# Copying 36 of 64 cache blocks to a bf16 scratch in memory ahead of memory attention

### Which function is being tuned?

```python
def mixer_sublayer(x, ...):          # retention || gated convolution, then w_out
    h = rmsnorm(x, ln_g)
    z = h @ w_in                     # q, k, v, g, bg, cg, hin
    ...

def memory_xattn_sublayer(x, ln_g, w_xq, w_xo, mk, mv):
    B, T, _ = x.shape
    h = rmsnorm(x, ln_g)
    q = (h @ w_xq).reshape(B, T, XA_HEADS, XA_DIM).astype(jnp.float32)
    s = jnp.einsum('bthd,bnhd->bhtn', q, mk.astype(jnp.float32)) * (XA_DIM ** -0.5)
    p = jax.nn.softmax(s, axis=-1)
    o = jnp.einsum('bhtn,bnhd->bthd', p, mv.astype(jnp.float32)).reshape(B, T, D_MODEL)
    return x + o.astype(x.dtype) @ w_xo

# yp: prompt, mk, mv from the memory tokens; ys: sample, mk, mv = cache_mem_k, cache_mem_v (float32)
yp = ffn_sublayer(memory_xattn_sublayer(mixer_sublayer(yp)))
ys = ffn_sublayer(memory_xattn_sublayer(mixer_sublayer(ys)))
```

### What does the change do?

A scratch tensor of 36 blocks in bf16 is added in memory. The first eight blocks (keys) of each head and four of the eight value blocks of the first head are copied there by DMA from the cache, with the cast from float32 to bf16. Fifteen copies follow the norms of input tiles 12 to 16, three to a tile and ahead of the first key weights in GpSimd's program; twenty follow the four blocks of key weights, five to a block, and one comes ahead of the query weights. In memory attention these 36 blocks are loaded from the scratch, the other 28 from the cache as before.

```diff
+    k.cast = nc.dram_tensor("cast", [NCAST, 128, 2048], BF16, kind="Internal").ap()
...
+CASTS = list(range(0, 8)) + list(range(16, 24)) + list(range(32, 40)) + list(range(48, 56)) + list(range(8, 12))
+NCAST = len(CASTS)
...
-        src = k.ck if i < 8 else k.cv
-        pool.dma_start(out=k.ring[:, n % 4, :], in_=src[hd, i % 8]).then_inc(*S["d_c%d" % (n % 4)].tick(n))
+        if n in CASTS:
+            src = k.cast[CASTS.index(n)]
+            pool.wait_ge(*S["d_cast"].total())
+        else:
+            src = (k.ck if i < 8 else k.cv)[hd, i % 8]
+        pool.dma_start(out=k.ring[:, n % 4, :], in_=src).then_inc(*S["d_c%d" % (n % 4)].tick(n))
+
+    def cast(m):
+        hd, i = divmod(CASTS[m], 16)
+        pool.dma_start(out=k.cast[m], in_=(k.ck if i < 8 else k.cv)[hd, i % 8]).then_inc(*S["d_cast"].tick(m))
...
     weights(0, 2)
     pool.wait_ge(*S["d_x3"].at(3))
-    weights(2, k.wq[0])
+    weights(2, k.wk[0])
+    for n in range(12, 17):
+        pool.wait_ge(*S["v_xn"].at(n))
+        for m in range(3 * (n - 12), 3 * (n - 12) + 3):
+            cast(m)
+    for i in range(4):
+        weights(k.wk[i], k.wk[i] + 1)
+        for m in range(15 + 5 * i, min(20 + 5 * i, NCAST)):
+            cast(m)
...
+    for m in range(35, NCAST):
+        cast(m)
     weights(k.wq[0], k.wg[1] + 1)
```

More of the change, by code:

```diff
@@ L79 @@
     "d_norm d_idb d_cst d_mask d_rot d_rotp d_mem d_srp d_sr0 d_sr1 d_sr2 d_so0 d_so1 d_so2 d_mst0 d_mst1 d_mvo d_sc d_scp d_scs "
-    "d_sb0 d_sb1 d_x0 d_x1 d_x2 d_x3 d_w0 d_w1 d_w2 d_w3 d_c0 d_c1 d_c2 d_c3 d_m4 d_g d_y0 d_y1 "
+    "d_sb0 d_sb1 d_x0 d_x1 d_x2 d_x3 d_w0 d_w1 d_w2 d_w3 d_cast d_c0 d_c1 d_c2 d_c3 d_m4 d_g d_y0 d_y1 "
     "d_xa0 d_xa1 d_xa2 d_xa3 d_xa4 d_xb0 d_xb1 d_xb2 d_xb3 d_v0 d_v1 d_v2 d_v3"
```

### What does the profiler show before the change?

How to read it: one execution, slowest core, us unless ns; L and a number is a source line. 1 busy time by engine, 2 the same in 40 slices (tenths; PEclk the granted TensorE clock), 3 DMA queues, 4 the chain that set the end, 5 groups by cost and what they waited for, 6 DMA issues and landing times.

```text
span 2268.4 us, 33407 instructions; the slowest of 8 cores (2255.9 to 2268.4 us)
## 1 busy us (share of the span) xinstructions
PE 2183.3 (96%) x13264; PEld 1109.9 (49%) x13264; DVE 877.5 (39%) x1318; ACT 473.5 (21%) x941; POOL 115.3 (5%) x219
## 2 busy tenths in 40 slices
PE   5999999999999999999998999999999999999998
PEld 2445555555554445544444544454444544545443
DVE  3434677753221133435374122404324043240426
ACT  2333456740000033321343000000000000000012
POOL 0000000000000000111110000000000000000000
PEclk8999999999999999999999999999999999999999
DMA  9434248868669846999982344333443334335324
GB/s 234 142 84 68 38 92 187 176 154 193 106 105 158 178 82 113 151 156 152 174 149 49 63 75 75 64 60 63 75 75 66 60 61 77 73 68 98 59 56 167
DMA packets 46966, 242.46 MB, mean 107 GB/s; under 512 B 5600, under 2 KB 8160, under 8 KB 25056
## 3 DMA queue, kind: packets, MB, share of 16 engines
q0 software_dynamic: 30960, 178.30, 46.3%
q1 hardware_dynamic: 15856, 62.03, 8.3%
HBM read 398.01 MB, written 20.59 MB: 185 GB/s over the span
## 4 chain that ended last, share of the span: by engine, by line
PE 90%; DMA 5%; DVE 3%; issue 1%; ACT 1%; DVEq 0%; SPq 0%; POOL 0%; ACTq 0%; POOLq 0%
PE PS L342 43%; PE PS L1064 12%; PE PS L401 5%; PE PS L389 5%; PE PS L834 5%; PE PS L752 4%; PE PS L813 3%; PE PS L1037 3%; DMA RX<-xs 2%; PE PS L352 1%; PE PS L374 1%; DMA RA<-cv 1%; PE PS L682 1%; DMA RX<-xprev 1%; PE PS L668 1%
## 5 line engine op out<-in xcount | busy, mean ns | idle before, releaser
L342 PE MATMUL PS<-RH,SL 128*128 128x512 bf16 (+2 forms) x5616 | 928.8, 326 | 2.6 <-DVE RX L1598 2.0
L342 PEld LDWEIGHTS PS<-RH,SL 128*128 128x128 bf16 x5616 | 474.9, 98 | 452.0 <-issue 5.1
L1850 DVE TENSOR_TENSOR RA<-RA,PS 128x512 bf16<-128x512 f32 x132 | 65.3, 550 | 624.7 <-PE PS L342 623.7
L1064 PE MATMUL PS<-SL,RA 128*128 128x512 bf16 x1296 | 282.6, 379 | 0.7
L1870 DVE TENSOR_TENSOR RX<-RX,PS 128x512 f32<-128x512 f32 x360 | 246.1, 687 | 74.0 <-PE PS L1064 52.1
L1424 ACT ACTIVATE RA<-PS 128x512 f32<-128x512 f32 x132 | 55.5, 493 | 907.1 <-PE PS L342 899.9
L1064 PEld LDWEIGHTS PS<-SL,RA 128*128 128x128 bf16 x1296 | 125.8, 98 | 154.7 <-issue 4.9
L389 PE MATMUL PS<-RH,SL 128*128 128x512 bf16 (+2 forms) x816 | 138.7, 325 | 1.1 <-DVE RA L1639 0.6
L834 PE MATMUL PS<-SL,RA 128*128 128x512 bf16 x576 | 131.9, 382 | 0.1
L752 PE MATMUL PS<-SL,RA 128*128 128x512 bf16 x576 | 127.6, 383 | 4.3 <-DVE RX L1737 4.3
L1799 DVE TENSOR_TENSOR RX<-RX,PS 128x512 f32<-128x512 f32 x144 | 96.7, 686 | 47.9 <-PE PS L834 47.0
(11 more groups left out here) (189 smaller groups left out, 1560.0 us busy)
## 6 DMA issues: line engine op xcount, KB each, us to landing
SL<-w_in POOLq DMA_DIRECT2D x24, 1024.0 KB, 12.4
SL<-w_gate POOLq DMA_DIRECT2D x22, 1024.0 KB, 8.3
SL<-w_up POOLq DMA_DIRECT2D x22, 1024.0 KB, 8.1
SL<-w_down POOLq DMA_DIRECT2D x20, 1024.0 KB, 8.3
RA<-ck POOLq DMA_DIRECT2D x32, 512.0 KB, 9.9
RA<-cv POOLq DMA_DIRECT2D x32, 512.0 KB, 12.5
RX<-xp SPq DMA_DIRECT2D x13, 1024.0 KB, 7.2
RX<-xprev SPq DMA_DIRECT2D x8, 1024.0 KB, 18.2
```

The source lines that it names most:

```text
L342: ins = pe.matmul(psf(k, b0 + i, n), w[:, kc, 128 * c:128 * c + 128], src[:, kc, t0:t0 + n], start=kc == 0, stop=kc == KC - 1)
L1064: ins = pe.matmul(psf(k, down_bank(n)), k.hid[:, g % 2, k_, 128 * t:128 * t + 128], w[:, k_, co:co + 512], start=k_ == 0, stop=k_ == 3)
L1850: dve.tensor_tensor(out=k.hid[:, g % 2, i % 4, t0:t0 + n], in0=k.gsb[:, t0:t0 + n], in1=psf(k, bank, n), op=ALU.mult).then_inc(*S["v_hid"] ...
```

### What were the times without the change?

| | us |
|---|---|
| median of 3 runs | 2272.0 |
| profiled execution | 2270.09 |
| its span, slowest core | 2268.4 |
| TensorE (PE) busy, whole span | 2183.3 (96%) |
| VectorE busy | 877.5 (39%) |
| ScalarE busy | 473.5 (21%) |
| median from issue to landing, key block / value block | 9.9 / 12.5 |

### Faster or slower?

The kernel now needs 1.3% more time.

The changed kernel takes 2301.03 us against 2272.64 us (medians of 5 runs each): 1.3% slower, ratio 1.0127 (95% interval 1.0115 to 1.0139). The profiled execution took 2301.03 us, its slowest core 2299.5 us.

What follows compares the result with a forecast made beforehand. TensorE was taken to bound the kernel everywhere, with the DMA engines close behind in memory attention. From 2272 us, 6 us won in attention and 3 us lost before the key stage gave 2269 us, range 2257 to 2287.

Steps and rivals of the forecast that it cites:

- a copy takes about 3.3 us: Value and key stages: a 512 KB block at the queue's attention rate, 43.07 MB in 275 us, takes about 3.3 us.
- the end of the fifteen at 171 us: Ahead of the first key weights: 49 us of casts and some 6 us of rotary tables, from about 116.5 us.
- the loss at 2 to 3 us: Key stage start: first key weights land near 178 us, the stage starts at 175.88 us; 2 to 3 us lost.
- the queue's mean load in the value and key stages: Value and key stages: 36 casts, about 119 us, fall where the queue has room, at DMA shares 0.37 and 0.32.
- The gain in attention: Memory attention: 36 of 64 cache loads read half, which wins 6 us; the rest of the idle time is kept.
- 6.4 us of waits for the cache: Memory attention: TensorE's two waits named for cache loads, 3.3 and 3.1 us, are won.
- the way to the other side: Key stage: copies at half rate end near 220 us, some 45 us wait, about 2311 us; no chance of its own.

### Why was the prediction wrong?

It forecast 2269 us; the kernel takes 2301.03. The picture of the mechanism was right, and one term of the sum was mis-sized.

**The main cause: the first key weights wait in the DMA queue behind fifteen copies, and TensorE waits 34.6 us for them.** The weights are issued at 155.4 us, no later than before, but land at 206.5 us, where the key stage could start at about 172 us. With these fifteen copies left out, and the other 21 kept, the weights land 10.9 us after their issue, the stall is gone, and the kernel takes 0.9979 of the time before (0.9969 to 0.9989).

**The step that failed: "a copy takes about 3.3 us".** The forecast took the price of a copy from memory to memory from that of a load onto the chip with the same cast, 512 KB at the queue's rate in attention. It put the end of the fifteen at 171 us and the loss at 2 to 3 us. They ended near 199 us. A copy takes about 4.7 us when copies run alone (1.57 MB written in 14 us, 0.524 MB each). The load reads 1 MB of memory and writes on chip; the copy reads the same 1 MB and writes another 0.5 MB back to memory, and that write is not free. Three rates show it, in bytes read from and written to memory together:

- attention before the change, 1000 to 1025 us: 4.13 MB written on chip, twice that read, 330 GB/s;
- the copies: 1.57 MB written and 3.14 read in 14 us, 336 GB/s;
- copies of half a block in float32: 1.67 MB written and 1.67 read in 10 us, 334 GB/s.

Such windows hold few packets of 32 KB, so each rate is rough. A longer stretch bears them out. Between the landings of the first two key weight blocks the queue carries five copies and one weight block (2.10 MB read). In the changed kernel that takes 29.7 us (mean of the cores) for 9.96 MB, 335 GB/s; with the copies of half a block in float32 it takes 22.1 us for 7.34 MB, 332 GB/s.

The first of the three rates, from the queue of the kernel before on core 2:

```profile
DMA packets 993, 4.15 MB, mean 166 GB/s; under 512 B 112, under 2 KB 112, under 8 KB 863
## 3 DMA queue, kind: packets, MB, share of 16 engines
q0 software_dynamic: 991, 4.13, 101.8%
```

With the half blocks in float32 the stall fell to 12.6 us; with the same copies cut into eight times as many packets it stayed at 35.9 us. So the bytes set a copy's price, and not the packets. No run left out the cast and kept the bytes; that the cast adds nothing rests on attention's loads, which cast, too, and reach the same rate. The forecast's own error was to price by bytes written at the destination, without asking which side of the transfer was full. At 4.7 us, fifteen copies are 71 us; with the last input tile and the rotary tables (some 3.3 MB at the same rate, about 10 us) they would end at 195 us by this estimate, counted from the first issue at 114.0 us; they ended near 199.

The Trainium skill, in "HBM Reference", section "Specifications (TRN2)", gives about 358 GB/s of memory bandwidth per core when both cores of a pair run. By it, if reads and writes share it, which the page doesn't say, a copy of 1.57 MB in all would be an estimated 4.4 us. The traces come to 330 to 336 GB/s, somewhat lower, and the measurement decides.

**Room in a stage is not room in front of a deadline.** The forecast weighed all 36 copies against the queue's mean load in the value and key stages, 0.37 and 0.32, and found them to fit. They did, just (0.99 in the key stage after the change, and no other key weights came late). But the share is a mean. The fifteen are issued from 114.0 to 146 us, and the weights behind them, which can't be issued before 155.4 us, because their slot comes free only then, are needed at about 172 us. What the stall cost was the backlog at that moment.

The profile shows the queue taken in order: the three copies issued last ahead of the weights landed just before them, and the second weights 30.5 us after the first. Of the queues on which SyncE and ScalarE issue, the Trainium skill says in "DMA: Bandwidth & Descriptors", section "Queues, rings and completion order", that each engine takes its ring in order, though a later transfer may finish writing before an earlier one. It doesn't say so there of GpSimd's queue; for that the landings above stand.

**What was right.** The gain in attention was forecast at 6 us, and 4.0 us were measured (465.6 to 461.6 us, mean of the cores, from attention's query projections to the first down projection). With all copies made but every block loaded from the cache, that stretch took 465.8 us. The forecast counted 6.4 us of waits for the cache, from the slowest core, as gone; over the eight cores these waits, between the same two points, were 4.4 us on average and fell to 1.1. The softmax on VectorE kept its 6.2 us of waits. And the way to the other side that was named, copies at half the rate with 2311 us, is the way it went, at some seven tenths of the rate (3.3 us against 4.7), so that it costs less. It got a small share of the chances, for which the traces gave no ground: no row of the kernel before showed a transfer from memory to memory.

**The rest of the sum.** 34.6 us of stall in place of a wait of 0.8 us for ScalarE, and 1.5 us for matmuls at the lower clock behind it, less 4.0 us in attention, make about 31 us; the slowest cores' spans differ by 31.1 (2299.5 less 2268.4), the medians by 28.4. On core 2 another 2 us go astray between the key stage and attention, and the value stage ends 1.5 us earlier; the causes of both stay open.

### What carries over to other kernels?

Price a copy from memory to memory by its bytes read plus its bytes written, at a rate taken from a stage in which the DMA engines are full; a cast to half the size then costs one and a half times a load. Before work is put into a queue that looks idle, look at what is issued next on that queue and when it must land: the price is the backlog at that moment, and not the mean load. If a load has a deadline and can't be issued earlier, put the extra work behind it, even a few instructions later: here twenty-one copies behind the first key weights cost nothing, and fifteen ahead cost 34.6 us. A load in another queue is not out of reach of the copies either: one of 1,152 KB took 57.7 us to land instead of 11.2.

### What did the runs show of the hardware?

Bytes read from and written to memory add up to 330 to 336 GB/s a core, with all eight cores at work, for loads, casting copies and plain copies alike, in packets of 4 KB or of 32 KB. Whether the core's engines or the shared memory set that limit isn't told apart here.

The size of the packets changes what a copy leaves to another queue. On the slowest core of each run, a rotary table of 1,152 KB, loaded by SyncE's queue, landed in 11.2 us before the change, in 57.7 us among copies in packets of 32 KB, and in 24.8 us among the same copies in packets of 4 KB, while the copies' own rate stayed (112 and 110 GB/s written). How the engines share out their time between two queues no run here tested further.

The stall also cost some clock. Windows of the changed kernel (busy us of PE, PEld, VectorE, ScalarE and GpSimd, granted clock, DMA share, GB/s):

```profile
170.00:180.00 10.00, 2.09 (x10) 0.77 (x8) 0.00 (x0) 0.60 (x1) 6.44 (x13) 0.78 0.80 113
180.00:190.00 10.00, 0.00 (x0) 0.00 (x0) 0.00 (x0) 0.00 (x0) 0.00 (x0) 0.50 1.06 154
190.00:200.00 10.00, 0.00 (x0) 0.00 (x0) 0.00 (x0) 0.00 (x0) 0.00 (x0) 0.50 0.87 113
200.00:210.00 10.00, 3.27 (x9) 1.24 (x10) 0.00 (x0) 0.00 (x0) 0.00 (x0) 0.51 1.22 160
210.00:220.00 10.00, 10.00 (x54) 4.78 (x53) 2.36 (x2) 2.04 (x2) 0.00 (x0) 1.00 0.94 105
```

While TensorE stood idle its granted clock fell to 0.50 of full speed, the 1.2 GHz level, and it was still there when the matmuls came back at 206.73 us. The first 32 of the key stage took 8.56 us, where 32 at full clock take 7.07: 1.5 us more.
